# Delta rule on all four array quarters, heads on token halves, and key-key products in one call a tile

### What is the reference?

```python
decay = jnp.exp(jnp.where(incl, gc[..., :, None] - gc[..., None, :], -jnp.inf))
kk = jnp.einsum('bhnid,bhnjd->bhnij', k, k)
lower = jnp.where(strict, beta[..., :, None] * kk * decay, 0.0) + jnp.eye(blen, dtype=f32)
...
def step(s, xs):
    u_c, w_c, qk_c, qd_c, kt_c, gt_c = xs
    v_new = u_c - jnp.einsum('bhld,bhde->bhle', w_c, s)
    o_c = jnp.einsum('bhld,bhde->bhle', qd_c, s) + jnp.einsum('bhij,bhje->bhie', qk_c, v_new)
    s = s * gt_c[..., None, None] + jnp.einsum('bhld,bhle->bhde', kt_c, v_new)
    return s, o_c
```

### What was edited?

In the delta stage a chunk's 64 tokens now lie on both halves of the partitions: one half of the partitions holds half of the heads, the other the other half. The products of a step go in one group, in an order that takes the four 64x64 quarters of the array in turn (QUARTERS), into two banks. The subtraction, the copy and the addition behind them are one instruction of 128 partitions each where there were two. The outputs' two products go to places of their own and are then added: ScalarE copies one out, VectorE adds the other (out_add). The projections have four banks where they had two.

In the first stage the activations are laid out by kind, chunk, pair and token; the key-key products of a tile are one call over the four quarters into two banks, of which the second also holds the gates' product. The solving steps come three places later. Loads and stores follow the new layouts: UT comes in 16 transfers where it came in 8, the gates go out in 4 stores where they went in 2, the scalars come as one plane for each kind, and the rows for the own chunks are taken in other pieces. The queries' and the outputs' products, not shown, follow the same pattern as keys_state and new_state.

```diff
     REST = (len(PIECES) - HALVES) // 2
-    POS, SCAN_LAST, KK_LAST = 8, 5, 4
...
         xT_lo = [ph.sb(f"a_xT_lo{i}", [P, KT, EDGE + width(BLOCKS - 2 + i)], F32R) for i in range(2)]
-        act = [ph.sb(f"a_act{i}", [P, G, N]) for i in range(2)]
...
-        psAB = ph.ps("a_psAB", [P, 512])
-        psK = ph.ps("a_psK", [P, 512])
+        psK = ph.ps("a_psK", [P, 2, 512])
+        psAB = psK[:, 1]
...
         kk_at = {}
-        for b in range(BLOCKS):
-            first = POS - 1 if b < BLOCKS - 1 else KK_LAST
-            for n in range(4):
-                kk_at[b + (first + n) // POS, (first + n) % POS] = 2 * b + n // 2, n % 2
+        for t in range(2 * BLOCKS):
+            b, x = (t // 2 + 1, KK[t % 2]) if t // 2 < BLOCKS - 1 else (t // 2, KK_LAST[t % 2])
+            kk_at[b, x] = t
+        kk_before = [sum(c < b for c, x in kk_at) for b in range(BLOCKS)]
 
...
         solve_steps = {(b, x): [] for b in range(LAST) for x in range(POS)}
         for n in range(SOLVED):
-            plan = [("load_near", 4), ("load_decays", 2), ("load_betas", 6), ("kvar", 7), ("lnk", 7), ("args", 8), ("diff", 9),
-                    ("scalars", 9), ("decay", 10), ("near", 11), ("start", 11)]
-            plan += [("rec", j, 12 + (j + 1) * REC_SLOTS // B) for j in range(1, B - 1)]
-            plan += [("solved", 12 + REC_SLOTS), ("store", 14 + REC_SLOTS)]
+            plan = [("load_near", POS), ("load_decays", 2), ("load_betas", 6), ("kvar", 10), ("lnk", 10), ("args", 11), ("diff", 12),
+                    ("scalars", 12), ("decay", 13), ("near", 14), ("start", 14)]
+            plan += [("rec", j, 15 + (j + 1) * REC_SLOTS // B) for j in range(1, B - 1)]
+            plan += [("solved", 15 + REC_SLOTS), ("store", 17 + REC_SLOTS)]
...
+        def places(g):
+
+            p = g % PAIRS
+            return slice(p, p + 2) if g // PAIRS == 1 else slice(p // 2, PAIRS, 2)
+
+        def act_of(b, g):
+
+            p = g % PAIRS
+            return act[b % 2][:, g // PAIRS, :, p if g // PAIRS == 1 else p % 2 * 2 + p // 2, :]
+
+        def by_chunk(x):
+            return x.rearrange("p (c i) -> p c i", i=C)
...
                 for e in range(2):
-                    sp.dma_start(there[n * q:n * (q + 1), e * PAIRS:(e + 1) * PAIRS].rearrange("n h i -> h n i"),
-                                 x[e::2, 0:N].rearrange("h (n i) -> h n i", n=n)).then_inc(ok, 16)
+                    for a in range(2):
+                        sp.dma_start(there[n * q:n * (q + 1), 4 * a + 2 * e:4 * a + 2 * e + 2].rearrange("n h i -> h n i"),
+                                     x[4 * a + e:4 * a + e + 3:2, 0:N].rearrange("h (n i) -> h n i", n=n)).then_inc(ok, 16)
                     if q == BLOCKS - 1:
...
-            def take_kk(t, half):
-                e.wait_ge(kk_ps, 2 * t + half + 1)
+            def take_kk(t):
+                e.wait_ge(kk_ps, t + 1)
                 if t >= 2:
                     e.wait_ge(kk_out[t % 2], KK_OUT * (t // 2))
-                e.activation(kk[t % 2][:, half * PAIRS:(half + 1) * PAIRS, :], psK[:, 0:PAIRS * C].rearrange("p (h i) -> p h i", h=PAIRS),
-                             ACT.Copy).then_inc(kk_ok, 1)
+                for half in range(2):
+                    op = e.activation(kk[t % 2][:, :, :].rearrange("p (a e b) i -> p e a b i", a=2, e=2)[:, half],
+                                      psK[:, half, 0:PAIRS * C].rearrange("p (a b i) -> p a b i", a=2, b=2), ACT.Copy)
+                op.then_inc(kk_ok, 1)
...
+                if kk_before[b]:
+                    pe.wait_ge(kk_ok, kk_before[b])
...
-            def keys_keys(t, half):
-
-                b, a = t // 2, t % 2
-                x, rows_e = act[b % 2], slice(half * C, (half + 1) * C)
-                pe.wait_ge(silu, AT[b, 2 * PAIRS - 1] + 1)
-                if t or half:
-                    pe.wait_ge(kk_ok, 2 * t + half)
+            def keys_keys(t, b):
+
+                a, x = t % 2, act[t // 2 % 2]
+                pe.wait_ge(silu, AT[t // 2, 2 * PAIRS - 1] + 1)
+                pe.wait_ge(ab_s, S_AB * b + 2)
+                if t:
+                    pe.wait_ge(kk_ok, t)
                 for p in range(PAIRS):
-                    for c2 in range(2):
-                        at = slice(a * P + c2 * C, a * P + (c2 + 1) * C)
-                        last = nc.tensor.matmul(psK[c2 * C:(c2 + 1) * C, p * C:(p + 1) * C], x[rows_e, PAIRS + p, at],
-                                                x[rows_e, PAIRS + p, at], start=True, stop=True)
+                    for e, c2 in ((0, 0), (1, 1), (0, 1), (1, 0)):
+                        rows_e, at = slice(e * C, (e + 1) * C), slice(a * P + c2 * C, a * P + (c2 + 1) * C)
+                        last = nc.tensor.matmul(psK[c2 * C:(c2 + 1) * C, e, p * C:(p + 1) * C], x[rows_e, 1, 2 * a + c2, p, :],
+                                                x[rows_e, 1, 2 * a + c2, p, :], start=True, stop=True)
                 last.then_inc(kk_ps, 1)
...
-    LOADS, ULOADS = 7, 8
+    QUARTERS = ((0, 0), (1, 1), (0, 1), (1, 0))
+    LOADS, ULOADS = 7, 16
     CHUNKS = 8
...
-    XBUFS, BANKS, STAGES, ROWS, AHEAD = 3, 2, 4, 3, 2
+    XBUFS, BANKS, STAGES, ROWS, AHEAD = 3, 4, 4, 3, 2
...
-        psD = [x[:, 1, 2 * C:4 * C].rearrange("p (a c) -> p a c", a=2) for x in psC]
-        psX = ph.ps("d_psX", [P, 2, W])
-        psO = psX[:, :, 0:PAIRS * C].rearrange("p e (a c) -> p e a c", a=PAIRS)
-        psQ = psX[:, :, PAIRS * C:]
+        psC = ph.ps("d_psC", [P, 2, W])
+        psS, psV, psD = (psC[:, :, 2 * C * i:2 * C * (i + 1)].rearrange("p x (y c) -> p x y c", y=2) for i in range(3))
+        psX = ph.ps("d_psX", [P, BANKS, W])
+        psO = psX[:, 0:2, 0:PAIRS * C].rearrange("p e (a c) -> p e a c", a=PAIRS)
+        psQ = psX[:, 0:2, PAIRS * C:]
+        psQS, psOV = ([psX[:, 2 * i:2 * i + 2, 2 * C * k:2 * C * (k + 1)].rearrange("p x (y c) -> p x y c", y=2) for i in range(2)] for k in range(2))
         ps12 = psB[:, 0:H * B].rearrange("p (h i) -> p h i", h=H)
...
+        def half_of(x):
+            return slice(x * C, (x + 1) * C)
...
+        def turned(x, two):
+
+            return x[:, 2 * two:2 * two + 2, :].rearrange("p y i -> p (y i)")
...
         def load_UT(eng, x):
             n, first = x // 2, 4 * (x % 2)
-            for c2 in range(2):
-                for a in range(2):
-                    for e in range(2):
-                        at = slice(c2 * C + e * B, c2 * C + (e + 1) * B)
-                        eng.dma_start(UT[x % UBUFS][at, a, :, e * B:(e + 1) * B], d.diag[:, n, e, first + 2 * a + c2])\
+            for a in range(2):
+                for e in range(2):
+                    at = slice(a * C + e * B, a * C + (e + 1) * B)
+                    for c in range(4):
+                        eng.dma_start(UT[x % UBUFS][at, c, :, e * B:(e + 1) * B], d.diag[:, n, e, first + c, a * PAIRS:(a + 1) * PAIRS])\
                             .then_inc(UT_in[x % UBUFS], 16)
...
-                    half = slice(c2 * C, (c2 + 1) * C)
+                for x in range(2):
+                    half = half_of(x)
...
+                    sp.dma_start(DT[half].rearrange("p n y i -> p (n y) i"),
+                                 d.gcC[2 * T0:].rearrange("n (y b) i -> b (n y) i", b=2)[x].partition_broadcast(C)).then_inc(own_in, 16)
+                    sp.dma_start(egq[half].rearrange("p n (a b) i -> p (n a) (b i)", a=2),
+                                 d.gcC[2 * T0:].rearrange("n (a e b) i -> e (n a) (b i)", a=2, e=2)[x].partition_broadcast(C)).then_inc(own_in, 16)
...
             def state_decayed(n):
-                for x in range(2):
-                    two = slice(2 * x, 2 * x + 2)
-                    g.wait_ge(v_state, 2 * n + x + 1)
-                    g.tensor_tensor(sgt[:, two, :], S[n % 2][:, two, :], gt[:, n, two].unsqueeze(2).to_broadcast([P, 2, C]), ALU.mult)\
-                        .then_inc(g_sgt, 1)
+                g.wait_ge(v_state, n + 1)
+                g.tensor_tensor(sgt[:, :, :], S[n % 2][:, :, :], gt[:, n, :].unsqueeze(2).to_broadcast([P, PAIRS, C]), ALU.mult).then_inc(g_sgt, 1)
...
             def new_values(n):
-                t, c = chunk(n)
-                for x in range(2):
-                    at = slice(x * HW, (x + 1) * HW)
-                    e.wait_ge(t_vn, 2 * n + x + 1)
-                    if n >= 2:
-                        e.wait_ge(t_ds, 2 * (n - 2) + x + 1)
-                    if n - 2 >= 2 * T0:
-                        e.wait_ge(t_o, 2 * (n - 2 - 2 * T0) + x + 1)
-                    e.activation(vn[c, at], psV[x][c, :], ACT.Copy).then_inc(s_vn, 1)
+                e.wait_ge(t_vn, n + 1)
+                e.activation(vn[:, :].rearrange("p (a y c) -> p a y c", a=2, y=2), psV, ACT.Copy).then_inc(s_vn, 1)
...
-            def keys_state(n, x):
-                t, c = chunk(n)
-                pe.wait_ge(v_state, 2 * n + x + 1)
-                if n % 2 == 0 and x == 0:
+            def keys_state(n):
+                t = n // 2
```

(166 more changed lines are left out.)

237 lines of the change are left out of this document (119 added, 118 removed).

### What did one profiled run look like?

The page is one execution under the profiler, slowest core; times in us unless marked ns, Lnnn a source line. Parts: engine busy times, 40 slices in busy tenths (PEclk is TensorE's granted clock), DMA queues, the critical chain, the costliest instruction groups (busy, mean ns, idle before and its releaser), DMA issues. The chain is left out here.

```text
span 1473.1 us, 32244 instructions; the slowest of 8 cores (1448.8 to 1473.1 us)
## 1 busy us (share of the span) xinstructions
PE 1288.7 (87%) x13017; PEld 1091.4 (74%) x13017; DVE 820.3 (56%) x1754; ACT 649.7 (44%) x1148; POOL 343.2 (23%) x490
## 2 busy tenths in 40 slices
PE   3899999989898989377999899999699668969997
PEld 3799988989898889355776677776578546658886
DVE  4545889797979694134675447542244336743222
ACT  5767676767575644134223143242233325632111
POOL 4412121312121211023433332121234520000000
PEclk9899999999999999658999789999897759977887
DMA  7323372536567654493654887688755352353100
GB/s 176 101 70 116 78 122 88 92 87 97 90 154 110 170 81 113 114 229 98 162 170 137 140 221 207 180 168 219 209 145 110 105 172 72 101 182 100 37 29 16
DMA packets 260748, 186.68 MB, mean 127 GB/s; under 512 B 189766, under 2 KB 221638, under 8 KB 256376
## 3 DMA queue, kind: packets, MB, share of 16 engines
q1 hardware_dynamic: 247432, 159.10, 44.8%
q10 hardware_dynamic: 13168, 25.52, 6.6%
HBM read 132.52 MB, written 54.21 MB: 127 GB/s over the span
## 5 line engine op out<-in xcount | busy, mean ns | idle before, releaser
L76 PE MATMUL a_psG<-a_xT_hi,a_w_hi 128*128 128x260 f32 (+1 forms) x1088 | 322.1, 296 | 28.7 <-DVE a_act L825 21.1
L78 PE MATMUL a_psG<-a_xT_hi,a_w_lo 128*128 128x260 f32 (+1 forms) x1088 | 311.9, 287 | 0.0
L77 PE MATMUL a_psG<-a_xT_lo,a_w_hi 128*128 128x260 f32 (+1 forms) x1088 | 311.2, 286 | 0.0
L825 DVE SCALAR_TENSOR_TENSOR a_act<-a_psG,a_taps,a_act 128x256 f32<-128x256 f32 x408 | 194.7, 480 | 127.9 <-ACT a_act L700 121.2
L76 PEld LDWEIGHTS a_psG<-a_xT_hi,a_w_hi 128*128 128x128 f32 x1088 | 209.0, 192 | 37.3 <-DVE a_act L825 24.0
L77 PEld LDWEIGHTS a_psG<-a_xT_lo,a_w_hi 128*128 128x128 f32 x1088 | 209.3, 192 | 0.0
L78 PEld LDWEIGHTS a_psG<-a_xT_hi,a_w_lo 128*128 128x128 f32 x1088 | 208.8, 192 | 0.0
L1489 ACT ACTIVATE d_vn<-d_psC 64x256 f32<-64x256 f32 x128 | 48.3, 378 | 301.8 <-PE d_psC L1694 297.0
L1727 PE MATMUL d_psX<-b_w_hi,b_xT_hi 128*128 128x512 f32 (+1 forms) x264 | 113.1, 428 | 5.9 <-DMA b_xT_lo<-xT 3.3
L1810 DVE TENSOR_TENSOR d_S<-d_sgt,d_psC 128x128 f32<-128x128 f32 x128 | 33.8, 287 | 149.9 <-PE d_psC L1703 114.8
L1727 PE MATMUL d_psX<-b_w_lo,b_xT_hi 128*128 128x512 f32 (+1 forms) x264 | 113.5, 430 | 0.0
(11 more groups left out here) (376 smaller groups left out, 2616.2 us busy)
## 6 DMA issues: line engine op xcount, KB each, us to landing
d_conv_T<-qkvB SPq DMA_DIRECT2D x16, 1024.0 KB, 7.5
a_x<-in_x_prompt ACTq DMA_DIRECT2D x28, 512.0 KB, 4.0
qkvB<-a_act SPq DMA_DIRECT2D x14, 1024.0 KB, 4.5
b_xT_hi<-xT SPq DMA_DIRECT2D x24, 512.0 KB, 4.7
b_xT_lo<-xT SPq DMA_DIRECT2D x24, 512.0 KB, 5.6
b_stage<-in_w_in ACTq DMA_DIRECT2D x40, 256.0 KB, 5.3
d_krow<-krow SPq DMA_DIRECT2D x32, 256.0 KB, 8.9
rows_b<-b_rows SPq DMA_DIRECT2D x28, 256.0 KB, 5.0
```

The costliest lines, as they stand in the source:

```text
L76: nc.tensor.matmul(out, x_hi, w_hi, start=first, stop=False)
L77: nc.tensor.matmul(out, x_hi, w_lo, start=False, stop=False)
L78: return nc.tensor.matmul(out, x_lo, w_hi, start=False, stop=last)
L825: v.scalar_tensor_tensor(out, product_place(n, XN)[:, first:first + N], taps[:, tap, g:g + 1], out, ALU.mult, ALU.add).then_inc(conv, 1)
```

### How long did it take before?

| | |
|---|---|
| median of 3 runs | 1467.67 us (1462.85 to 1547.48) |
| the profiled execution's own time | 1474.85 us |
| its slowest core's span | 1473.1 us |
| spans of the eight cores | 1448.8 to 1473.1 us |
| TensorE busy, 25 to 600 us (first stage) | 534.08 of 575 us, granted clock 0.98 |
| TensorE busy, 640 to 1150 us (delta stage) | 466.52 of 510 us, granted clock 0.90 |
| VectorE, ScalarE, GpSimd busy, 640 to 1150 us | 251.76, 156.05, 161.57 us |
| DMA share, 640 to 1150 us | 0.66 |

### Did it help?

Change in run time: +5.8%.

The kernel got slower: 1552.4 us median against 1470.6 us on the same chip, ratio 1.058 (1.053 to 1.063). The profiled execution's slowest core spans 1549.6 us. Where a median and a ratio differ in this document, the ratio leaves disturbed runs out.

The account below looks back on a forecast made before the run. The prediction took TensorE to set the pace in both stages. From 1467.7 us it took 42 and 5 (delta stage) and 20 (first stage) and added 13 (loading, start and seam): about 1413 us, range 1378 to 1446.

Parts of the forecast that it names:

- Four quarters bring a group of 16 instructions to about 0.35 us: Delta stage: each 16-instruction group of 64x64 products, spread over four array quarters, was expected to take about 0.35 us.
- 1.35 us: Delta stage: expected saving per chunk, 0.3 + 0.75 + 0.3 us, from spreading the instruction groups over four quarters.
- A third of the delta stage's gain is lost again, and 8 us at the load for the own chunks: Delta stage: about a third lost to vector work, unshrunk transfers and restarts; finer loading adds 8 us.
- 18 of 60 us: Delta stage: some 60 us saved over roughly 50 chunks with projections behind them, counted as 42 us after losses.
- 42 + 5 - 13: Delta stage gains of 42 us and 5 us (last eight chunks), against 8 us finer loading and 5 us start and seam.
- The key-key calls save 20 us in the first stage: First stage: 64 calls become 32 longer ones, about 0.5 us a tile plus 0.2 us of dropped shape change: 20 us.
- The strongest way to a slower time is small transfers that set the chunk's pace, 1480 us: Delta stage: smaller, more numerous transfers keep chunks near 8 us and double the stalls, giving 1480 us; slower: 0.03.

### Why was the prediction wrong?

The main cause: the change moved the steps of the triangular solve, and with that the load of a group's key-key blocks fell behind the stores of the group before it in the sync queue. Five times it went out late, in the case looked at 15 us (at 409.00 us, where the stores ahead of it began at 393.92 us). ScalarE, which works in order, waited 86.7 us in all for the step that needs it, and TensorE behind ScalarE for 94 us. The first stage, seam included, went from 610.8 to 724.6 us. Three runs show it: with the load put in front of the stores in its place and all else kept, the first stage took 654.5 us, which is 70 us of the 114 us; with only the later plan in the old kernel it took 726.6 us; with only this load one place later in the old kernel it took 648 us, 37 us more, and the kernel was 2.9% slower.

Point by point:

- "Four quarters bring a group of 16 instructions to about 0.35 us": right in kind, a little too good. It took 0.40 us, after 0.61 and 1.07 us, and a steady chunk went from 7.62 to 6.51 us, 1.1 us where I had said 1.35 us. The difference is also one of reading: I took 0.68 and 1.14 us for the old groups, their length to the last end, while from start to next start they took 0.61 and 1.07 us. The Trainium skill, page "TensorEngine Tiling (Array Packing)", section "Key Properties", says that different tiles of the array can execute weight loads and matmuls in parallel. The trace agrees: one, two and four quarters took 1.07, 0.61 and 0.40 us. The order hardly matters: with the two products of a quarter side by side a group took 0.41 us.
- "A third of the delta stage's gain is lost again, and 8 us at the load for the own chunks": the 8 us were right, the third was too little. On the slowest core the 50 chunks with projections behind them took 433.6 us before and 413.9 us after. The steady part fell from 50 x 7.62 to 50 x 6.51 us, by 55 us, and what lies above it rose from 53 to 88 us. The wait at the own chunks grew by 7.7 us (17.3 to 25.0). So besides that wait 28 us were lost again, half of the 55 us, where I had said 18 of 60 us. 11 us of it are TensorE's waits for a load of the projections' inputs (3.3 to 14.6 us); the granted clock was 0.85 in this stage (750 to 1240 us) and had been 0.90. The delta stage as a whole gained 29.9 us on the mean of the cores, where my terms gave 34 us (42 + 5 - 13). That they are close is in part luck: the chunks behind those 50 gained 9 us and not 5 us.
- "The key-key calls save 20 us in the first stage": this is the step that failed, as a forecast of that stage. The calls did become cheap: 32 instructions go by in 0.69 us, where 16 took 0.68 us. But the stage took 114 us more and not 20 us less. I priced it by its calls and read the rest of the diff as bookkeeping. The same diff moved the load of the key-key blocks by four places and the solving steps behind it by three, and I put no time on that. In the profile before, the stage looks bound by TensorE (534 of 575 us busy), and that is why I took nothing else for able to set its length. It was so only as long as ScalarE was held up for no more than 1.5 us at a time by the solve's first step.
- "The strongest way to a slower time is small transfers that set the chunk's pace, 1480 us", with a chance of 0.03 for slower: the place and the size were wrong. Chunks ran at 6.5 us. The transfers did hurt, but by their turn in one queue, in the other stage.

What the runs leave over: with the load in front, the first stage was still 44 us longer than before (654.5 against 610.8 us). On its faster cores (637 us) a pair of blocks took 72.7 us against 67.7 us. Two causes are in question there, and no run separates them. One is the recurrence of the triangular solve: VectorE was busy 36.6 of 38 us in the block into which the later plan had packed all of it. The other is the one call a tile in the bank that also holds the gates' product: TensorE stood 43.1 us ahead of these calls on one such core, and at most 3.0 us before. When the recurrence was moved on by four places its block fell from 38.6 to 30.2 us, but a wait of 11.3 us appeared in the next one, because the next group's first step then stood behind it on VectorE, and the first stage took 650.6 us. On the slower cores (662 to 670 us) four or five stalls of 4 to 7 us came on top, in which TensorE and ScalarE stopped in mid stream while a row store was being issued. In the one looked at VectorE did nothing either. Moving the load away from that store changed nothing (1496.7 against 1493.6 us). What stops the engines there stays open. The new kernel with all solving steps at their old places was not run, so what the rest of the change would give by itself was not measured.

### What carries over to other kernels?

When a diff shifts entries of a schedule, write out which queue they are in and what now stands in front of them, above all loads that fall on the same slot as a burst of stores: here one place cost 37 us in the first stage. A stage whose main engine is 93% busy still hangs on every in-order engine that frees its buffers, so price the moves of small steps too, not only the work taken from the main engine. And a wait that the profile puts down to an engine's copy is to be followed back through that engine's own idle time before the bank or the copy is blamed.

### What did the runs show of the hardware?

- Issuing the row store held the sync queue for 2.4 to 12.9 us in the kernel before and for 5.4 to 14.4 us in the kernel after, on the eight cores. Where it was short, issuing what stood behind it was long (2.40 us and then 7.83 us for two loads in the kernel before, 5.38 us and then 10.43 us for one load in the kernel after). Together they held the queue for 10 to 18 us before and 12 to 17 us after. The stores beside it took 0.5 to 0.6 us each.
- Sixteen 64x64 instructions took 1.07 us in one quarter of the array, 0.61 us in two and 0.40 us in four; in a second order over the four, 0.41 us.
- TensorE stopped for 4 to 7 us between two partial products with nothing that the profile names but "issue", and ScalarE at the same moment with "remote". It came in three kernels where the load had been moved ahead of the stores, on some cores and not on others, and not where the recurrence was moved as well.
